# Ends of blocks: the second root of a pair of norms from sums of x squared, x times s and s squared

### What does this kernel compute?

```python
def _rmsnorm(x, w):
    xf = x.astype(jnp.float32)
    y = xf * lax.rsqrt(jnp.mean(xf * xf, axis=-1, keepdims=True) + EPS)
    return (y * w.astype(jnp.float32)).astype(x.dtype)
...
        h = _rmsnorm(x, norm_pre_mix[l]) * (1.0 + sc1) + sh1
        mix, s_new, v_rows = _mixer(h, s0, lb[l], w_in[l], gm_ln_w[l], gm_ln_b[l], gm_ws[l], gm_bs[l],
                                    hg_norm_w[l], w_branch_a[l], w_branch_b[l], w_out[l])
        x = x + g1 * _rmsnorm(mix, norm_post_mix[l])
        h = _rmsnorm(x, norm_pre_ffn[l]) * (1.0 + sc2) + sh2
...
        x = x + g2 * _rmsnorm(f, norm_post_ffn[l])
```

### What was edited?

With s the gated output of a block before its norm and r the reciprocal of its root, the new x is x + r s, so the sum of its squares is (sum of x x) + 2 r (sum of x s) + r r (sum of s s). The sums of x x are kept (X2); GpSimd makes x s and adds up the s s of tiles 0 to 5 while the block's last products run; VectorE and ScalarE make those of tiles 6 and 7, TensorE sums them into PSUM bank 1. The second root follows from VectorE operations on 80 columns. ScalarE copies the spread first reciprocal to SBUF (RSPREAD). VectorE then updates tiles 0 to 3 of X and GpSimd tiles 4 to 7. The next block's first two chunks are interleaved by halves of the features (`paired`). The weights' order and the low parts are moved to fit. The core of the diff:

```diff
...
+        XSUM = at("xsum", [P, 2, T], F32, RING + 59904)
+        SSUM = at("ssum", [P, 2, T], F32, RING + 62464)
+        XNEXT = at("xnext", [P, 2, T], F32, RING + 65024)
+        RSPREAD = at("rspread", [P, T], F32, RING + 65024)
+        SNEXT = at("snext", [P, 2, T], F32, RING + 67584)
+        XLAST = at("xlast", [P, 2, T], F32, RING + 70144)
+        AMN = at("amn", [P, KD, SEQS], F32, O_M + 8416 + 1024)
         TSUM = at("tsum", [TS, 2 * CW], F32, RING + 70656)
...
 
                 return rb.unsqueeze(1).broadcast_to([P, n, rb.shape[1]])
 
-            def pre_norm_dve(l, w, shift, scale, parts, with_stats=True, lows=None):
-
-                sh, sc = mod_tile(l, shift), mod_tile(l, scale)
-                if with_stats:
-                    dve.wait_ge(x_ready, see.n[id(x_ready)])
+            def next_scale(l, w, shift, scale):
+
+                sc = mod_tile(l, scale)
                 dve.wait_ge(ada_made, max(made_group(l, shift), made_group(l, scale)))
-                st(V.scalar_tensor_tensor(AM[:, :, :], MOD[:, sc:sc + KD, :], 1.0,
+                st(V.scalar_tensor_tensor(AMN[:, :, :], MOD[:, sc:sc + KD, :], 1.0,
                                           VEC[:, 1, w + 8 * l:w + 8 * l + 8].unsqueeze(2).broadcast_to([P, KD, SEQS]),
                                           ALU.add, ALU.mult))
+
+            def pre_norm_dve(l, shift, parts, norm, lows=None):
+
+                sh = mod_tile(l, shift)
+                dve.wait_ge(x_ready, see.n[id(x_ready)])
                 ht = HT2 if parts is None else HT
                 if parts is None:
                     dve.wait_ge(sem("pause_made"), 5)
-                st(V.tensor_tensor(samples(ht), samples(X), seq(AM), ALU.mult))
-                rb = rstd_dve(3, lows)
+                bank = 3 if parts is None else 5
+                rb = PS[:, bank, 0:T]
 
                 def half(h):
 
                     ks = slice(4 * h, 4 * h + 4)
+                    if h:
+                        dve.wait_ge(post_pool, POOL_POST * norm + 4)
+                    st(V.tensor_tensor(samples(ht[:, ks]), samples(X[:, ks]), seq(AMN[:, ks]), ALU.mult))
+                    if h == 0:
+                        see.next(sem("rstd_spread"))
                     st(V.tensor_tensor(ht[:, ks, TP:T], ht[:, ks, TP:T], over_k(rb[:, TP:T], 4), ALU.mult))
                     see.step(V.tensor_tensor(samples(ht[:, ks]), samples(ht[:, ks]),
                                              seq(MOD[:, sh + 4 * h:sh + 4 * h + 4, :]), ALU.add), sem("hs_made"))
                 for d in range(KD):
                     if d % 4 == 0:
                         half(d // 4)
-                    made.append(see.note(V.scalar_tensor_tensor(ht[:, d, 0:TP], X[:, d, 0:TP], AM[:, d, 0:1],
+                    made.append(see.note(V.scalar_tensor_tensor(ht[:, d, 0:TP], X[:, d, 0:TP], AMN[:, d, 0:1],
                                                                 rb[:, 0:TP], ALU.mult, ALU.mult), sem("xr_made")))
                     if parts is None:
                         continue
...
                                          ALU.mult), sem("gate_made"))
 
...
+            def gated_chunk(c, k):
+
+                dve.wait_ge(psum_out, c + 1)
                 s = slice(2 * k, 2 * k + 2)
...
+                for d in (2 * k, 2 * k + 1):
+                    V.tensor_scalar(SA[:, d, 0:TP], SA[:, d, 0:TP], AM[:, d, 0:1], None, ALU.mult)
+                V.tensor_tensor(samples(SA[:, s]), samples(SA[:, s]), seq(AM[:, s]), ALU.mult).then_inc(post_dve, 1)
+
+            def gate_times_x():
+
+                for d in (6, 7):
+                    V.tensor_scalar(SA[:, d, 0:TP], X[:, d, 0:TP], AM[:, d, 0:1], None, ALU.mult)
+                st(V.tensor_tensor(samples(SA[:, 6:8]), samples(X[:, 6:8]), seq(AM[:, 6:8]), ALU.mult))
+
+            def post_norm_dve(c, norm):
+
+                last = PS[:, 2:4, 0:T]
+                for m in range(2):
+                    if m == 0:
+                        dve.wait_ge(sem("tile_ended"), norm + 1)
+                    else:
+                        dve.wait_ge(post_act, ACT_POST * norm + 5)
+                    V.tensor_tensor(XLAST[:, m, :], last[:, m, :], SA[:, 6 + m, :], ALU.mult).then_inc(post_dve, 1)
+                dve.wait_ge(post_dve, DVE_POST * norm + 5)
+                V.tensor_tensor(samples(SA[:, 6:8]), samples(last), seq(AM[:, 6:8]), ALU.mult).then_inc(post_dve, 1)
+
+                nsq[0] += KD
+                see.next(std_made)
+                see.step(V.reciprocal(RSTD[:, 0:TQ], RST[:, 0:TQ]), sem("recip_made"))
+                see.next(sem("rstd_spread"))
+                w, r = RST[:, P:P + TQ], RSTD[:, 0:TQ]
+                st(V.tensor_tensor(w, PS[:, 1, P:P + TQ], r, ALU.mult))
+                st(V.scalar_tensor_tensor(w, PS[:, 1, 0:TQ], 2.0, w, ALU.mult, ALU.add))
+                st(V.tensor_tensor(w, w, r, ALU.mult))
+                st(V.tensor_tensor(X2[:, :], X2[:, :], w, ALU.add))
+                V.tensor_scalar(X2[:, :], X2[:, :], 0.0, None, ALU.max).then_inc(post_dve, 1)
+
+                see.next(sem("rstd_spread"))
+                dve.wait_ge(post_act, ACT_POST * norm + 7)
+                for q in range(2):
+                    s = slice(2 * q, 2 * q + 2)
+                    made = see.note(V.tensor_tensor(SA[:, s, :], SA[:, s, :], over_k(RSPREAD[:, :], 2), ALU.mult), dve_step)
+                    if q == 0:
+                        see.next(std_made)
+                        see.step(V.reciprocal(RSTD[:, 0:TQ], RST[:, 0:TQ]), sem("recip_made"))
+                    dve.wait_ge(dve_step, made)
+                    V.tensor_tensor(X[:, s, :], X[:, s, :], SA[:, s, :], ALU.add).then_inc(x_ready, 2)
+                    see.n[id(x_ready)] = see.n.get(id(x_ready), 0) + 2
 
...
                     if k == 3:
                         after(c)
                 gate_dve(l, 16, G1)
-                for k in range(4):
-                    if k < 3:
-                        after(BASE[l, "O"] + k)
-                        gated_chunk(BASE[l, "O"] + k, k)
-                post_norm_dve(BASE[l, "O"] + 3)
-                pre_norm_dve(l, 32, SH2, SC2, (H1H, H1L) if l == 0 else None,
-                             lows=BEFORE[ENDS[BASE[l, "O"] + 3]] + HI_UNITS - 1)
+                for k in range(3):
+                    gated_chunk(BASE[l, "O"] + k, k)
+                    if k == 2:
+                        gate_times_x()
+                        next_scale(l, 32, SH2, SC2)
+                    after(BASE[l, "O"] + k)
+                post_norm_dve(BASE[l, "O"] + 3, 2 * l)
+                pre_norm_dve(l, SH2, (H1H, H1L) if l == 0 else None, 2 * l)
                 after(BASE[l, "O"] + 3)
                 if l == 0:
                     states_stored(dve, 0)
                     for i in range(11):
                         for j in range(2):
                             after(GU_BASE + 2 * i + j)
-                            if i + j == 0:
+                            if i == 0 and j:
                                 pause_turned(0)
                         dve.wait_ge(psum_out, GU_BASE + 2 * i + 2)
...
                 act.wait_ge(sq_used, nsq[0])
                 A.activation(RST[:, 0:TQ], PS[:, 6, 0:TQ], ACT.Sqrt, bias=EPST[:, 0:1], scale=1.0 / D).then_inc(std_made, 1)
 
...
+            def out_chunk(c, k, norm):
 
                 j = k % 2
                 if k == 3:
                     A.activation(ROOT1[:, :], ONES[:, 0:1], ACT.Sqrt)
...
                     see.next(sem("gate_made"))
+                    act.wait_ge(post_pool, POOL_POST * norm + 2)
+                    for m in range(2):
+                        if m == 0:
+                            act.wait_ge(post_dve, DVE_POST * norm + 4)
+                        else:
+                            act.wait_ge(unit_used, ENDS[c])
+                        square(PS[:, 2 + m, 0:T])
+                        A.activation(SNEXT[:, m, 0:TP], PS[:, 2 + m, 0:TP], ACT.Square,
+                                     scale=AM[:, 6 + m, 0:1]).then_inc(post_act, 1)
+                    act.wait_ge(post_dve, DVE_POST * norm + 6)
+                    A.activation(SNEXT[:, :, TP:T], SA[:, 6:8, TP:T], ACT.Square).then_inc(post_act, 1)
                     root_quarters()
                     for m in range(2):
...
+                        ins = A.activation(SA[:, 6 + m, 0:TP], PS[:, 2 + m, 0:TP], ACT.Copy, scale=AM[:, 6 + m, 0:1])
+                    ins.then_inc(psum_out, 1)
+                    act.wait_ge(sem("rstd_spread"), 3 * norm + 3)
+                    A.activation(RSPREAD[:, :], PS[:, 4, 0:T], ACT.Copy).then_inc(post_act, 1)
+                    act.wait_ge(post_dve, DVE_POST * norm + 7)
+                    A.activation(RST[:, 0:TQ], X2[:, :], ACT.Sqrt, bias=EPST[:, 0:1], scale=1.0 / D).then_inc(std_made, 1)
+                    hi_next(c)
+                    return
+                act.wait_ge(unit_used, ENDS[c])
+                for m in range(2):
```

(179 more changed lines are left out.)

73 lines of the change are left out of this document (24 added, 49 removed).

### Where does the old version spend its time?

The page is one execution under the profiler, slowest core; times in us unless marked ns, Lnnn a source line. Parts: engine busy times, 40 slices in busy tenths (PEclk is TensorE's granted clock), DMA queues, the critical chain, the costliest instruction groups (busy, mean ns, idle before and its releaser), DMA issues.

```text
span 1883.2 us, 29363 instructions
## 1 busy us (share of the span) xinstructions
PE 1821.7 (97%) x11888; PEld 1415.9 (75%) x11888; DVE 965.4 (51%) x1307; ACT 756.3 (40%) x927; POOL 171.3 (9%) x203
## 2 busy tenths in 40 slices
PE   7999999999999999999999999999999999999997
PEld 5977999997999988879999974356556655555553
DVE  5477555556444445586645642355455544433333
ACT  4534434544434335334344442244444444333322
POOL 1400015400000004000055010000000000000000
PEclk9999999999999999999999999999999999999999
DMA  9745455682665645534467639999999999999986
GB/s 354 223 142 163 126 188 168 209 283 90 203 211 180 238 132 179 169 101 123 163 200 214 234 128 407 398 397 392 405 402 397 392 409 389 331 328 361 380 314 242
DMA packets 257485, 488.04 MB, mean 259 GB/s; under 512 B 16951, under 2 KB 145081, under 8 KB 257346
## 3 DMA queue, kind: packets, MB, share of 16 engines
q1 hardware_dynamic: 247936, 458.02, 68.7%
q0 software_dynamic: 9392, 28.05, 4.7%
q10 hardware_dynamic: 18, 0.04, 0.0%
HBM read 473.45 MB, written 12.59 MB: 258 GB/s over the span
## 4 chain that ended last, share of the span: by engine, by line
PE 77%; DMA 9%; DVE 8%; ACT 3%; issue 2%; SPq 0%; POOL 0%; DVEq 0%; ACTq 0%; POOLq 0%
PE ps L2770 13%; PE ps L2771 12%; PE ps L2842 11%; PE ps L3600 6%; DMA mraw<-in_w_exp_down 5%; DMA mraw<-in_w_exp_up 3%; PE ps L3609 3%; PE ps L3493 2%; PE ps L3752 2%; PE ps L2741 2%; PE ps L3645 2%; PE ps L3646 2%; PE ps L3651 2%; DVE mhi L1531 1%; PE ps L3521 1%
## 5 line engine op out<-in xcount | busy, mean ns | idle before, releaser
L886 DVE TENSOR_TENSOR wlo<-raw,whi 128x1024 fp32r<-128x1024 f32 x244 | 297.4, 1239 | 305.4 <-ACT whi L1957 304.4
L2770 PE MATMUL ps<-h1h,whi 128*128 128x320 f32 x1248 | 382.9, 319 | 6.5 <-DVE h1l L993 3.9
L2771 PE MATMUL ps<-h1l,whi 128*128 128x320 f32 x1248 | 370.1, 309 | 0.0
L1957 ACT ACTIVATE whi<-raw 128x1024 fp32r<-128x1024 f32 x244 | 249.9, 1047 | 168.4 <-DMA raw<-in_w_in 48.8
L2770 PEld LDWEIGHTS ps<-h1h,whi 128*128 128x128 f32 x1248 | 234.6, 188 | 18.4 <-issue 11.7
L2771 PEld LDWEIGHTS ps<-h1l,whi 128*128 128x128 f32 x1248 | 235.1, 188 | 0.0
L1531 DVE TENSOR_TENSOR mhi<-mraw,mhi 128x2048 fp32r<-128x2048 f32 (+1 forms) x70 | 151.9, 2170 | 146.3 <-ACT mhi L2290 141.2
L2842 PE MATMUL ps<-h1h,wlo 128*128 128x320 f32 x1200 | 201.3, 310 | 0.0
L2842 PEld LDWEIGHTS ps<-h1h,wlo 128*128 128x128 f32 x1200 | 181.6, 188 | 0.8 <-issue 0.8
L2290 ACT ACTIVATE mhi<-mraw 128x2048 fp32r<-128x2048 f32 (+1 forms) x70 | 127.1, 1816 | 133.6 <-DMA mraw<-in_w_exp_up 85.6
L1762 DVE TENSOR_TENSOR mhi<-mraw,mhi 128x2048 fp32r<-128x2048 f32 (+1 forms) x35 | 75.9, 2169 | 127.2 <-PE ps L3651 112.9
(11 more groups left out here) (566 smaller groups left out, 3070.9 us busy)
## 6 DMA issues: line engine op xcount, KB each, us to landing
mraw<-in_w_exp_down SPq DMA_DIRECT2D x176, 512.0 KB, 10.5
raw<-in_w_in SPq DMA_DIRECT2D x128, 512.0 KB, 3.8
mraw<-in_w_exp_gate SPq DMA_DIRECT2D x123, 512.0 KB, 8.9
mraw<-in_w_exp_up SPq DMA_DIRECT2D x123, 512.0 KB, 10.6
raw<-in_w_ada SPq DMA_DIRECT2D x56, 512.0 KB, 3.8
mraw<-in_w_exp_gate SPq DMA_DIRECT2D x59, 384.0 KB, 6.7
mraw<-in_w_exp_up SPq DMA_DIRECT2D x59, 384.0 KB, 8.9
pause<-in_w_ada SPq DMA_DIRECT2D x32, 512.0 KB, 7.1
```

The costliest lines, as they stand in the source:

```text
L886: V.tensor_tensor(WLO[:, u % RAW_UNITS, 0:w], RAW[:, u % RAW_UNITS, 0:w], WHI[:, h % HI_UNITS, 0:w].bitcast(F32), ALU.subtract).then_inc(l ...
L1957: A.activation(WHI[:, h % HI_UNITS, 0:w], RAW[:, u % RAW_UNITS, 0:w], ACT.Copy).then_inc(hi_made, 1)
L2770: M.matmul(out_, w, v[0], start=start, stop=False, skip_group_check=True)
L2771: M.matmul(out_, w, v[1], start=False, stop=False, skip_group_check=True)
```

### How long did it take before?

| | |
|---|---|
| median of three runs | 1887.21 us (1884.81 to 1890.86) |
| the profiled execution's own time | 1885.34 us |
| its span in the profile | 1883.2 us |
| TensorE (matmul) busy | 1821.7 us, 97% |
| TensorE (weight load) busy | 1415.9 us, 75% |
| VectorE busy | 965.4 us, 51% |
| ScalarE busy | 756.3 us, 40% |
| GpSimd busy | 171.3 us, 9% |
| memory traffic | 488.04 MB, mean 259 GB/s |
| granted TensorE clock, mean | 0.998 |
| chain that ended last | PE 77%, DMA 9%, DVE 8%, ACT 3%, issue 2% |

### Faster or slower?

About level: a run takes 0.5% more time than it did.

The changed kernel takes 1896.81 us (median of five runs, 1895.01 to 1897.75) against 1887.21 us before (median of five, 1884.81 to 1890.86): a ratio of 1.005, 95% interval 1.0036 to 1.0063. It is 9.6 us slower; 9 us less had been forecast.

The account below looks back on a forecast made before the run. Around the change the core was taken to wait for a chain, not bandwidth. About 4 us per block end, 8 us for two, plus 1 us at the third, sum to 9 us: 1878 us, range 1870 to 1887.

Parts of the forecast that it names:

- Two multiplications, two additions, a reciprocal and a half-size pass: VectorE between first and second root: 3.1 us plus an estimated 1.3, second root used 3.9 us earlier than before.
- 3.9 less 0.76 for the added sums: Each block end: second root used 3.9 us earlier, thirty-two more sums costing up to 0.76; net about 4 us with pairing.
- About 1.1 us more ahead of the first root: Ahead of the first root: two squares and a small one added on ScalarE, about 1.1 us.
- up to 0.76 for thirty-two more sums: At each block end: thirty-two more sums cost up to 0.76 us.
- A copy of the spread, 0.4 us: In the chain at each block end: a copy of the spread is added, 0.4 us.
- Pairing the chunks hides a wait of 0.85 us: Behind the first block end: pairing the first chunks should hide most of the 0.85 us wait at 454.74.
- Little of the third end counts, as the weight stream follows: Behind the third end: weights stream at about 400 GB/s for long, so only 1 us of gain is counted.
- The way to the other side: Block sums: GpSimd passes of 3.5 us make TensorE wait some 6 us, about 1895 us; chance of slower 0.08.

### Why was the prediction wrong?

The forecast was 1878 us, by a chain shorter by 4 us at each of two block ends and a little at the third. The time was 1896.8 us, 9.6 above the kernel before. The main cause is GpSimd. Its passes of 128x640 with two operands, put beside VectorE to share the x update, block every VectorE pass that has both operands in SBUF until they end: 0.82 us became 1.4 to 2.2. With the x update given to VectorE alone the kernel took 1889.25 us, ratio 1.0014 to the kernel before and not 1.005. Four such passes put into the kernel before at each of two ends, on data that nobody uses, cost 7.5 us.

The first block end in pieces, in us, from the starts of instructions in the traces (tile 6 is the first of the last chunk's two; the last column is VectorE's x update without any GpSimd pass at the ends):

| from, to | before | changed | VectorE updates all of x | and no GpSimd sums |
|---|---|---|---|---|
| low products of tile 6, first root | 3.51 | 7.63 | 7.64 | 5.33 |
| first root, first multiplication | 2.25 | 4.27 | 4.26 | 2.80 |
| first multiplication, use of second root | 9.91 | 8.79 | 4.47 | 4.47 |
| use of second root, next block's first product | 2.72 | 2.72 | 2.71 | 2.72 |
| sum | 18.39 | 23.41 | 19.08 | 15.32 |

The second end, in the same pieces, where GpSimd's sums were over long before tile 6:

| from, to | before | changed | VectorE updates all of x |
|---|---|---|---|
| low products of tile 6, first root | 3.43 | 5.15 | 5.16 |
| first root, first multiplication | 2.25 | 3.98 | 2.81 |
| first multiplication, use of second root | 9.91 | 8.78 | 4.46 |
| use of second root, next block's first product | 2.72 | 2.72 | 2.72 |
| sum | 18.31 | 20.63 | 15.15 |

Point by point:

- *Two multiplications, two additions, a reciprocal and a half-size pass, 3.1 + 1.3 = 4.4 us, where 9.9 were.* The count of passes was right: 4.47 us without GpSimd beside it. The price was not. It came from rows in which GpSimd is idle, and what GpSimd's half of the update does to VectorE's half was put at nothing; with GpSimd at work the piece took 8.79 us. This is the step that decided. Where VectorE was free, at the second end of the kernel in which it updates all of x, the whole chain came out 3.2 us shorter, as the forecast's terms say (3.9 less 0.76 for the added sums).
- *About 1.1 us more ahead of the first root, and up to 0.76 for thirty-two more sums.* It was 4.1 at the first end. Some 2.3 of them are GpSimd again: its block sums held VectorE's passes on tiles 6 and 7, a 72-element scale (1.49 us for 0.23) and the low parts of the weights (3.73 for 2.36), so VectorE came to tile 6 late. The other 1.8 stay with no GpSimd pass at this end, and are what the two terms add up to: 0.8 for the sums of tiles 0 to 5, which TensorE makes between the low products of tiles 6 and 7, and about 0.9 for the order ScalarE and VectorE follow on tile 7, two squares and a product in turn.
- *A copy of the spread, 0.4 us.* It took 0.44, but in this piece the changed kernel lost 2.0 us at the first end: TensorE, busy 0.83 of the 2 us from 438, was granted half its clock from 440 on; it spread in 2.00 us, not 1.12, and came to it 0.6 us later. Where the clock held, in the kernel without GpSimd's sums, the piece lost 0.55. With unused products in these waits the clock held at the first end and that end was 0.3 us shorter, but the third was 2.8 longer and the kernel took 1900.99 us: the lower clock is not the main cause, and what it costs by itself was not separated.
- *Pairing the chunks hides a wait of 0.85 us.* It did not: from the first product to the fourth group of low products the pair took 14.9 us against 14.6, some of it at half clock. The wait was for tile 3 and lies in the first half of the features, which comes first in either order; only a wait for tiles 4 to 7 could be hidden.
- *Little of the third end counts, as the weight stream follows.* For a delay that is not so: 2.9 us were lost there, 1.8 ahead of the first routing product and 1.1 up to the routing sums, with a granted clock of 0.50 from 1140 to 1142 us; all of them reached the end (748.9 us from the routing sums, 748.8 before).
- *The way to the other side: GpSimd's passes of 3.5 us would make TensorE wait 6 us for the sums, 1895 us.* Right engine, wrong mechanism. A pass takes 1.6 to 2.6 us, TensorE waited 0.48 us, and VectorE paid.

With that one step put right the forecast would still have missed: 1889.25 us is above the kernel before and above the range of 1870 to 1887 us. In that kernel's trace the second end, taken to the fourth group of low products, is 2.7 us shorter than before (30.3 against 33.0). The first is 1.2 longer (34.2 against 33.0), with GpSimd's sums beside tile 6 and half clock in the spread, and the third, to the routing sums, 1.8 longer (27.2 against 25.4), where VectorE makes the second half of the operands late. So the change without its GpSimd part is not shown to win. A first end as short as in the first table's last column is shown only where part of the sums was left out.

The Trainium skill's page "SBUF — State Buffer" states the rule (section "Who interferes with whom"): a VectorE instruction with two SBUF inputs contends with a GpSimd instruction that reads SBUF, and whichever issues first holds the shared port for its whole length. The traces here agree: 0.81 us under GpSimd with one operand in PSUM, 1.4 to 2.2 with both in SBUF, each of these ending some 0.7 us after a GpSimd pass ended. Behind the copy to SBUF that the change made for GpSimd's sake, VectorE's multiplication lost the operand in PSUM that had kept it free; read from PSUM again, the changed kernel took 1892.46 us.

### What carries over to other kernels?

Half of an elementwise update given to GpSimd is not half the work off VectorE: while GpSimd reads SBUF, count each VectorE pass with two SBUF operands as waiting for the end of GpSimd's current pass, however short it is itself; passes with one tile and a scalar for each partition were held here too. Price a pass from a row in which the neighbours do what they will do after the change. Where GpSimd must run beside it, feed VectorE one operand from PSUM, or let GpSimd's passes end well before VectorE is on the critical chain: at the second end its sums were over 11 us ahead of tile 6, and the way to the first root grew by 1.7 us, no more than without any GpSimd pass at the first end (1.8).

### What did the runs show of the hardware?

- A pass of 72 elements with both operands in SBUF took 1.49 us beside GpSimd and 0.23 alone; one of 128 columns 1.63 and 0.28: the wait is for the end of the other engine's instruction, whatever the length of VectorE's own. Two passes with a tile and a scalar for each partition (256 elements) were held as well, 1.95 us together for 0.61.
- A GpSimd fill, which reads no tile, left a VectorE pass with both operands in SBUF at 0.42 us (at 1138.58 us in the changed kernel). Two passes with a tile and a scalar for each partition, beside fills of 640 elements added to the kernel before, took 1.13 us for 0.61.
- The block goes both ways. GpSimd's 640-element pass took 1.56 us where VectorE left it alone and 2.0 to 2.2 in the x update.
- In the changed kernel TensorE was granted half its clock from 440 to 446 us at the first end, after a stretch with 0.83 of 2 us busy, and again from 458 to 460 us, after standing idle from 452 to 456.8 us. Unused products kept it at full speed there; they shortened that end by 0.3 us and lengthened the third by 2.8.
